# Index scores of a sparse-attention layer: rectified and weighted by the vector engine straight from the bank, summed by GpSimd

## The chip, the cores and the metric

The kernel runs on one core of a Trainium2 chip. The metric is the device time of one execution in microseconds (us). A core has a matrix engine (TensorE, PE in the rows; PEld is its weight load), a vector engine (VectorE, DVE), a scalar engine (ScalarE, ACT), GpSimd (POOL) and SyncE (SP), which here only issues transfers. Each works through its own queue in order and waits on semaphores. TensorE writes its products into PSUM banks of 512 float32 columns, from which the other engines take them.

## What is computed

The program is a whole decoder layer: input projection, two attention groups side by side, output projection, and a dense feed-forward part. The change touches the index scores of the first attention group, which choose 256 keys for each query:

```python
def dsa_mixer(q, k, v, iq, iw, ik):          # 8 index heads of 32 columns, 2048 keys
    def block(i):                            # a tile of 128 queries
        ...
        logits = jnp.einsum('bqhd,bsd->bqhs', iqb, ik)
        index = jnp.einsum('bqh,bqhs->bqs', iwb, jax.nn.relu(logits)) * idx_scale
        index = jnp.where(causal[None], index.astype(jnp.float32), -jnp.inf)
        _, sel = lax.top_k(index, topk)
        ...
```

So for each tile of 128 queries, head h gives a 128 x keys product, which is rectified, weighted by one number for each query and head, and added over the eight heads.

## The kernel before

The attention stage works on 16 query tiles. Its frame is a list of 716 steps. In step s TensorE makes the scores of one key tile for four heads (`score`, lines 1574, 1575 and, where there is a mask, 1577), ScalarE takes their exponential (`exps`, line 1691), and TensorE multiplies the exponentials of step s - 3 with the values (`pv`, line 1601). Score banks are a ring of three, exponentials a ring of four.

Between these stand side jobs, which a planner (class `Schedule`, by a table of costs) puts into `sides[s]`: `max` jobs (TensorE scans a 512-column chunk of scores, line 1539, and VectorE takes its largest value, line 1757), `prep` and `aug` jobs (transposes, taken by ScalarE) and `idx` jobs, which are the index scores. All side jobs share **three PSUM banks**: TensorE may write the bank of job r only when the reader of job r - 3 is done with it (`side_bank`). Every step has its place in the queue of each engine, and each engine's queue is written out in the order of the steps.

An `idx` job is a tile t, a head h and a chunk c of up to 512 keys; tiles 2 to 15 have 304 of them, in the order head by head. TensorE multiplies (line 1551), **ScalarE** rectifies the bank into a ring of four SBUF buffers, `relu` (line 1685), and **VectorE** weights the buffer and writes it (h = 0, line 1791) or adds it (line 1794) to the row of scores `index`. VectorE does that one step later than its other jobs, by a list `held`. The `idx` jobs of a tile stand together: mostly two to a step, in a stretch of 5 to 18 steps. In the trace these 14 stretches are easily found, from tile 2 at 501.6 us to tile 15 at 1802.5 us.

When a tile's scores are complete, a search of 24 counts finds the threshold of its 256 largest, while the next tile's stretch runs. One count is ScalarE's (line 1698); after each, **GpSimd** moves the threshold with three tiny instructions (lines 1397, 1399 and 1401, the second waits for the count), and ScalarE's next count waits for the third. GpSimd also adds the finished outputs (lines 1385, 1389), splits queries and keys into two parts (lines 1326, 1334 and others) and writes masks.

The names in the rows: `a_ps_side` are the three side banks, `a_ps_st` the score banks, `a_ps_o` the output banks, `a_index` and `shared` the score rows of odd and even tiles (`shared` also holds the ring and the exponentials), `a_iw` the weights, `a_tk` and `a_halves` the threshold's numbers, `a_junk_a` what a count writes, `a_q` what ScalarE takes from an `aug` job, `a_fin` and `a_oacc` a finished output and its sum, `a_nmax` and `a_junk_v` what the largest value's scan writes, `a_zd`, `a_q_hi`, `a_daug` a tile's queries and their two parts.

Of the kernel before, what the change touches and what calls it, by code (L numbers as in the profile page):

```python
# [26 lines left out]
ALU = mybir.AluOpType  # L27
ACT = mybir.ActivationFunctionType
AX = mybir.AxisListType

P = 128
# [644 lines left out]
CHUNK = 512  # L676
# [5 lines left out]
SIDE_BANKS = 3  # L682
PT_RING = 4
Q1_RING = 3
RELU_RING = 4
# [362 lines left out]
def attention_phase(nc, z, kc, vc, o_mix, begin, mix_in, mix_ld):  # L1048

    plan = Schedule()  # L1050
    quads, steps, sides = plan.quads, plan.steps, plan.sides
# [4 lines left out]
    side_no, scan_no, mask_no, relu_no, turn_no, evac_no, aug_no, set_no = {}, {}, {}, {}, {}, {}, {}, {}  # L1056
# [51 lines left out]
    with ExitStack() as ctx:  # L1108
# [19 lines left out]
        index, relu, p_t = begin.index, begin.relu, begin.p_t  # L1128
# [38 lines left out]
        iw = begin.iw  # L1167
# [17 lines left out]
        ps_side = [psum(f"a_ps_side{b}", CHUNK) for b in range(SIDE_BANKS)]  # L1185
# [5 lines left out]
        side_done = sem("a_side_done")  # L1191
# [4 lines left out]
        relu_done = sem("a_relu_done")  # L1196
# [114 lines left out]
        def _(pool):  # L1311
# [53 lines left out]
            def prep_gates(t):  # L1365
# [6 lines left out]
                pool.tensor_copy(iw[:, t % 4], zk[:, at:at + IDX_HEADS]).then_inc(gate_in, 1)  # L1372
                pool.tensor_copy(gate[:, t % 4], zk[:, at + 8:at + 32]).then_inc(gate_in, 1)

            def accumulate(n):
                kind, i, g = quads[n]
                pool.wait_ge(fin_done, n + 1)
                col = 256 * g + (0 if kind == "D" else 512 + 512 * (i % 2))
                dst = oacc[:, col:col + 256]
                if kind in "CD":  # L1380
                    busy = i - 1 if kind == "C" else i
                    if busy >= 1 and g == 0:

                        pool.wait_ge(out_done["N" if kind == "C" else "D"], 16 * busy)
                    pool.tensor_copy(dst, fin[:, n % 2]).then_inc(acc_done, 1)
                else:

                    pool.wait_ge(acc_done, n)
                    pool.tensor_tensor(dst, dst, fin[:, n % 2], ALU.add).then_inc(acc_done, 1)
# [52 lines left out]
            for s in range(S + PV_LAG + 1):  # L1442
                while waiting:
                    move_threshold(*waiting.pop(0))
                for n in finish_at.get(s, ()):
                    accumulate(n)
                for i, g in block_at.get(s, ()):
                    block_mask(i, g)
                for job in q_splits.get(s, ()):
                    prep_q(*job)  # L1450
                if s == plan.after("D", 0):
                    first_mask(1)
                if s in key_splits:
                    prep_keys(key_splits[s])
                    prep_gates(key_splits[s])
                if s in iq_splits:
                    prep_iq(iq_splits[s])
                for name, t, c in plan.chores[s]:
                    if name == "above":
                        below_part(t, c)  # L1460
                for m, c in enumerate(plan.counts[s]):
                    if m + 1 < len(plan.counts[s]):
                        move_threshold(*c)
                    else:
                        waiting.append(c)
# [171 lines left out]
        def _(act):  # L1637
# [36 lines left out]
                    act.wait_ge(st_done, plan.last[n - Q1_RING] + 1)  # L1674
                act.activation(q_1[:, n % Q1_RING, :, :], ps_side[side_no[("aug", n)] % SIDE_BANKS][:, :].rearrange("p (b k) -> p b k", b=4), ACT.Copy).then_inc(evac_done, 1)

            def rectify(job):
                _, t, h, c = job
                r = relu_no[job]
                w = min(CHUNK, (t + 1) * P - c * CHUNK)  # L1680
                act.wait_ge(side_done, scan_no[job] + 1)
                if r >= RELU_RING:

                    act.wait_ge(index_done, r - RELU_RING + 1)
                act.activation(relu[:, r % RELU_RING, 0:w], ps_side[side_no[job] % SIDE_BANKS][:, 0:w], ACT.Relu).then_inc(relu_done, 1)

            def exps(s):
                act.wait_ge(st_done, s + 1)
                if s >= PT_RING:
# [12 lines left out]
            for s in range(S):  # L1702
                for job in sides[s]:
                    if job[0] == "prep":
                        prep(job)
                    elif job[0] == "aug":
                        take_aug(job[1])
                    elif job[0] == "idx":
                        rectify(job)
                exps(s)  # L1710
                for t, m in plan.counts[s]:
                    count(t, m)

        @block.vector
        def _(dve):
# [62 lines left out]
            def index_unit(job):  # L1778
                _, t, h, c = job
                w = min(CHUNK, (t + 1) * P - c * CHUNK)  # L1780
                r = relu_no[job]
                dve.wait_ge(relu_done, r + 1)
                dst = index[t % 2][:, c * CHUNK:c * CHUNK + w]
                weight = iw[:, t % 4, h:h + 1]
                if h == 0 and c == 0:
                    dve.wait_ge(gate_in, 2 * (t + 1))
                if h == 0:
                    if t >= 4 and c == 0:

                        dve.wait_ge(mask_d_done, mask_d_value(t - 2))  # L1790
                    dve.tensor_scalar(dst, relu[:, r % RELU_RING, 0:w], weight, None, ALU.mult).then_inc(index_done, 1)
                else:
                    dve.wait_ge(index_done, relu_no[("idx", t, h - 1, c)] + 1)
                    dve.scalar_tensor_tensor(dst, relu[:, r % RELU_RING, 0:w], weight, dst, ALU.mult, ALU.add).then_inc(index_done, 1)

            def peak(t, c):

# [118 lines left out]
                settle()  # L1916
                dve.reciprocal(gate[:, t % 4], gate[:, t % 4]).then_inc(gate_done, 1)

            held = []
            for s in range(S + PV_LAG + 1):  # L1920
                before = len(held)
                for job in sides[s]:
                    if held and side_no[job] - side_no[held[0]] > SIDE_BANKS:
                        index_unit(held.pop(0))
                        before -= 1
                    if job[0] == "max":
                        mask(job)
                        if job == last_max[job[1]]:
                            set_aug(job[1])
                    elif job[0] == "idx":  # L1930
                        held.append(job)
                while before > 0:
                    index_unit(held.pop(0))
                    before -= 1
                for name, t, c in plan.chores[s]:
                    if name == "peak":
                        peak(t, c)
                    elif name == "set":
                        set_search(t)
                    elif name == "above":  # L1940
                        above_part(t, c)
                    elif name == "room":
                        find_room(t)
                    elif name == "rank":
                        rank(t, c)
                    else:
# [1200 lines left out]
```

## Time and profile before

| | |
|---|---|
| median of three executions | 3676.82 us (3675.75 to 3679.52) |
| the profiled execution | 3671.02 us, of which its span 3669.1 us |
| attention's steps | 463 to 2069 us of the span |
| busy in the span | PE 94%, DVE 65%, ACT 49%, POOL 33% |

The busy share of an engine is the share of the span in which at least one of its instructions ran. Matmuls overlap, so that a PE that is busy for 94% is not one at its peak. A row of the stretch view ends with the granted clock of TensorE as a share of 2.4 GHz (0.5 is 1.2 GHz).

### The profile page before, as it was taken

The page shows a single profiled execution, that of the slowest core. Times are in us where ns is not written, and L with a number is a line of the kernel's source. Part 1 is how long each engine was busy: PE and PEld are TensorE (multiplying, and loading weights), DVE is VectorE, ACT ScalarE, POOL GpSimd, SP SyncE. Part 2 cuts the span into 40 slices and gives each one's busy share as a digit, 9 for nine tenths or more (in the row PEclk, how much of TensorE's full clock was granted, in tenths as well). Part 3 has the DMA queues.
Part 4 walks back from the last instruction along what each step waited for, and adds up shares of the span by engine and source line. Part 5 has one row for each costly group of instructions (what it writes and reads, how often), then busy time and mean ns, then how long its engine had stood idle before and what let it go on. Part 6 is the DMA issues. An engine that isn't in the chain of part 4 may idle for free. (4 is left out here: it accounts for less than half of the span.)

```text
span 3669.1 us, 55672 instructions
## 1 busy us (share of the span) xinstructions
PE 3450.6 (94%) x19082; PEld 2956.4 (81%) x19082; DVE 2367.3 (65%) x4879; ACT 1796.6 (49%) x3058; POOL 1207.0 (33%) x1960
## 2 busy tenths in 40 slices
PE   6999879899999999999999899799999999999998
PEld 6999767678888878788878688588888788888876
DVE  8998366577676776677674354856554657665354
ACT  3443145677777677767856333433333333333232
POOL 5442134454443333333222033523221425332031
PEclk9999899999999999999999999899999999999999
DMA  4344310000000000000000255332224542322444
GB/s 157 128 147 154 81 28 24 24 17 20 14 17 17 10 17 8 17 8 5 10 7 27 92 150 178 109 115 89 80 84 172 174 147 92 104 95 87 141 138 171
DMA packets 189699, 289.61 MB, mean 79 GB/s; under 512 B 33394, under 2 KB 129778, under 8 KB 189426
## 3 DMA queue, kind: packets, MB, share of 16 engines
q1 hardware_dynamic: 185300, 285.11, 23.5%
q8 instruction: 150, 2.46, 0.3%
q10 hardware_dynamic: 4128, 1.05, 0.1%
q14 instruction: 121, 0.99, 0.1%
HBM read 211.15 MB, written 74.97 MB: 78 GB/s over the span
## 5 line engine op out<-in xcount | busy, mean ns | idle before, releaser
L1691 ACT ACTIVATE shared<-a_ps_st 128x512 f32<-128x512 f32 x716 | 437.1, 614 | 285.1 <-PE a_ps_st L1577 147.4
L2802 PE MATMUL f_ps<-f_x_four,f_w_hi 128*128 128x512 f32 x1408 | 437.6, 392 | 11.6 <-DVE f_w_lo L2940 11.6
L2802 PE MATMUL f_ps<-f_x_three,f_w_hi 128*128 128x512 f32 x1056 | 325.4, 389 | 1.7 <-DVE f_w_lo L2940 1.7
L2802 PEld LDWEIGHTS f_ps<-f_x_four,f_w_hi 128*128 128x128 f32 x1408 | 266.6, 190 | 68.3 <-DVE f_w_lo L2940 13.2
L1601 PEld LDWEIGHTS a_ps_o<-a_vsl,shared 128*128 128x128 f32 x2176 | 293.2, 198 | 19.1 <-DVE a_fin L1908 0.7
L1399 POOL TENSOR_SCALAR a_tk<-a_tk,a_halves 128x1 f32<-128x1 f32 x336 | 106.0, 315 | 581.2 <-ACT a_junk_a L1698 579.6
L1601 PEld LDWEIGHTS a_ps_o<-a_dv,shared 128*128 128x128 f32 x2176 | 286.1, 194 | 12.0
L1601 PE MATMUL a_ps_o<-a_vsl,shared 128*128 128x65 f32 x2176 | 284.8, 275 | 0.0
L1601 PE MATMUL a_ps_o<-a_dv,shared 128*128 128x65 f32 x2176 | 277.1, 271 | 0.0
L2802 PE MATMUL f_ps<-f_x_four,f_w_lo 128*128 128x512 f32 x704 | 275.8, 392 | 0.0
L2835 PE MATMUL f_ps<-f_w_hi 128*128 128x512 f32 x680 | 265.7, 391 | 4.8 <-DVE f_w_lo L2949 4.8
L2945 DVE TENSOR_TENSOR f_w_lo<-shared,f_w_hi 128x1024 fp32r<-128x1024 f32 x85 | 117.6, 1384 | 229.8 <-ACT f_w_hi L2873 229.8
L2835 PE MATMUL f_ps<-f_w_lo,f_w_hi 128*128 128x512 f32 x680 | 264.7, 389 | 0.0
L2835 PE MATMUL f_ps<-f_w_hi,f_w_lo 128*128 128x512 f32 x680 | 264.6, 389 | 0.0
L1698 ACT ACTIVATE a_junk_a<-a_index,a_tk 128x512 bf16<-128x512 f32 (+6 forms) x168 | 231.7, 1379 | 64.1 <-DVE a_halves L1814 35.8
L2861 ACT ACTIVATE f_w_hi<-f_st 128x512 fp32r<-128x512 f32 x176 | 110.6, 631 | 308.0 <-PE f_ps L2802 281.0
L325 PE MATMUL p_ps<-pw_hi,px_hi 128*128 128x384 f32 (+1 forms) x672 | 225.1, 335 | 30.4 <-DVE pw_lo L434 29.9
L1698 ACT ACTIVATE a_junk_a<-shared,a_tk 128x384 bf16<-128x384 f32 (+6 forms) x168 | 213.6, 1272 | 70.9 <-POOL a_tk L1401 41.4
L2873 ACT ACTIVATE f_w_hi<-shared 128x1024 fp32r<-128x1024 f32 x85 | 90.2, 1061 | 319.1 <-PE f_ps L2835 305.3
L2802 PEld LDWEIGHTS f_ps<-f_x_three,f_w_hi 128*128 128x128 f32 x1056 | 198.0, 188 | 43.5 <-DVE f_w_lo L2940 2.6
L325 PE MATMUL p_ps<-pw_lo,px_hi 128*128 128x384 f32 (+1 forms) x672 | 224.3, 334 | 0.0
L325 PE MATMUL p_ps<-pw_hi,px_lo 128*128 128x384 f32 (+1 forms) x672 | 224.3, 334 | 0.0
(378 smaller groups left out, 8818.6 us busy)
## 6 DMA issues: line engine op xcount, KB each, us to landing
shared<-in_w_down SPq DMA_DIRECT2D x88, 512.0 KB, 3.4
px_raw<-in_x_t SPq DMA_DIRECT2D x48, 512.0 KB, 4.6
shared<-in_w_gate SPq DMA_DIRECT2D x44, 512.0 KB, 4.9
shared<-in_w_up SPq DMA_DIRECT2D x44, 512.0 KB, 4.8
g_scratch<-shared SPq DMA_DIRECT2D x22, 1024.0 KB, 7.5
shared<-g_scratch SPq DMA_DIRECT2D x88, 256.0 KB, 3.5
z_scratch<-p_z SPq DMA_DIRECT2D x16, 768.0 KB, 4.1
o_scratch<-a_oacc SPq DMA_DIRECT2D x32, 256.0 KB, 2.1
```

The source lines that it names most:

```text
L325: mm = pe.matmul(bank[n % 8][:, 0:w], xs[:, j, k * P:(k + 1) * P], ws[:, j, k, 0:w], start=(k == 0 and i == 0), stop=(j not in (0, 3) and ...
L1399: last = mine(pool.tensor_scalar(moved, cnt, (t + 1) * P - 2 * TOPK + 0.5, halves[:, m:m + 1], ALU.is_le, ALU.mult))
L1601: mm = pe.matmul(ps_o[n % 2][:, h * cols:(h + 1) * cols], p_t[:, s % PT_RING, h * P:(h + 1) * P], v, start=(j == 0 and h == 0), stop=(j == ...
L1691: act.activation(p_t[:, s % PT_RING, :], ps_st[s % ST_BANKS][:, :], ACT.Exp, scale=SCALE).then_inc(exp_done, 1)
L1698: act.activation(junk_a[:, 0:w], index[t % 2][:, 0:w], ACT.Sign, bias=thr, scale=-1.0, accum_out=cnt).then_inc(counted, 1)
L2802: mm = pe.matmul(out[:, :], w[:, j, k * P:(k + 1) * P], x_part(j, x)[:, k], start=(k == 0 and i == 0), stop=(k == 3 and i == 2))
L2835: mm = pe.matmul(acc(G, a)[:, :], x[:, s + 2, cols], w[:, s + half, :], start=(f == 0 and i == 0), stop=(f == FT - 1 and i == 2))
L2861: act.activation(slot(w_hi, j), source(m, j), ACT.Copy).then_inc(hi_done, 1)
L2873: act.activation(down_w(G, F, False), raw[:, 2 * (F % 2)].rearrange("p (a n) -> p a n", a=2), ACT.Copy).then_inc(hi_done, 1)
L2945: dve.tensor_tensor(down_w(G, F, True), raw[:, 2 * (F % 2)].rearrange("p (a n) -> p a n", a=2), down_w(G, F, False).bitcast(F32), ALU.subt ...
```

## The change

ScalarE's part of an `idx` job is gone (`rectify`). VectorE takes its place at the bank: one instruction, max with zero and times the weight, from PSUM into the `relu` ring, or for h = 0 into `index` itself (`index_unit`). It does so at the job's own place in the queue, without the list `held`. The adding is GpSimd's: `index_sum`, one instruction for each of the 266 jobs with h > 0, in the queue one step after the job, behind the threshold's moves and ahead of everything else of that step. A wait for the ring (job r needs the sum of job r - 4) moves from ScalarE to VectorE. The planner's tables are as they were. TensorE's and SyncE's queues have the same instructions in the same order.

```diff
+            def index_sum(job):
+                _, t, h, c = job
+                w = min(CHUNK, (t + 1) * P - c * CHUNK)
+                r = relu_no[job]
+                pool.wait_ge(relu_done, r + 1)
+                if h == 0:
+                    pool.sem_inc(index_done, 1)
+                    return
+                dst = index[t % 2][:, c * CHUNK:c * CHUNK + w]
+                pool.wait_ge(index_done, relu_no[("idx", t, h - 1, c)] + 1)
+                pool.tensor_tensor(dst, dst, relu[:, r % RELU_RING, 0:w], ALU.add).then_inc(index_done, 1)
...
                 while waiting:
                     move_threshold(*waiting.pop(0))
+                for job in sides[s - 1] if s else ():
+                    if job[0] == "idx":
+                        index_sum(job)
                 for n in finish_at.get(s, ()):
                     accumulate(n)
...
-            def rectify(job):
...
-                act.activation(relu[:, r % RELU_RING, 0:w], ps_side[side_no[job] % SIDE_BANKS][:, 0:w], ACT.Relu).then_inc(relu_done, 1)
...
-                dve.wait_ge(relu_done, r + 1)
-                dst = index[t % 2][:, c * CHUNK:c * CHUNK + w]
-                weight = iw[:, t % 4, h:h + 1]
+                dve.wait_ge(side_done, scan_no[job] + 1)
...
-                    dve.tensor_scalar(dst, relu[:, r % RELU_RING, 0:w], weight, None, ALU.mult).then_inc(index_done, 1)
-                else:
-                    dve.wait_ge(index_done, relu_no[("idx", t, h - 1, c)] + 1)
-                    dve.scalar_tensor_tensor(dst, relu[:, r % RELU_RING, 0:w], weight, dst, ALU.mult, ALU.add).then_inc(index_done, 1)
+                if h and r >= RELU_RING:
+
+                    dve.wait_ge(index_done, r - RELU_RING + 1)
+                dst = relu[:, r % RELU_RING, 0:w] if h else index[t % 2][:, c * CHUNK:c * CHUNK + w]
+                dve.tensor_scalar(dst, ps_side[side_no[job] % SIDE_BANKS][:, 0:w], 0.0, iw[:, t % 4, h:h + 1], ALU.max, ALU.mult).then_inc(relu_done, 1)
```

GpSimd's queue near the end of tile 13's stretch, before: a move of the threshold (three rows), then the split of the next queries.

```order
L1397 TENSOR_TENSOR a_tk<-a_tk,a_halves 128x1 [waits a_thr_moved]
L1399 TENSOR_SCALAR a_tk<-a_tk,a_halves 128x1 [waits a_counted]
L1401 TENSOR_TENSOR a_tk<-a_tk 128x1 [waits a_pool_own]
L1326 CAST a_q_hi<-a_zd 128x1024 [waits a_zD_ld,a_group_turned]
L1334 TENSOR_TENSOR a_daug<-a_zd,a_q_hi 128x8x64 [waits a_pool_own,a_group_turned]
```

The same place after the change (lines are those of the changed file):

```order
L1409 TENSOR_TENSOR a_tk<-a_tk,a_halves 128x1 [waits a_thr_moved]
L1411 TENSOR_SCALAR a_tk<-a_tk,a_halves 128x1 [waits a_counted]
L1413 TENSOR_TENSOR a_tk<-a_tk 128x1 [waits a_pool_own]
L1385 TENSOR_TENSOR a_index<-a_index,shared 128x256 [waits a_index_done,a_relu_done]
L1385 TENSOR_TENSOR a_index<-a_index,shared 128x512 [waits a_index_done,a_relu_done] x3
L1326 CAST a_q_hi<-a_zd 128x1024 [waits a_zD_ld,a_group_turned]
L1334 TENSOR_TENSOR a_daug<-a_zd,a_q_hi 128x8x64 [waits a_pool_own,a_group_turned]
```

Four sums now stand between a move and what followed it, and the next move stands behind them.

VectorE's queue in tile 15's stretch, before: the jobs wait for the ring's buffer (`a_relu_done`), and some stand behind the first scans of the jobs that follow.

```order
L1791 TENSOR_SCALAR a_index<-shared,a_iw 128x512 [waits a_relu_done] x3
L1794 SCALAR_TENSOR_TENSOR a_index<-shared,a_iw,a_index 128x512 [waits a_index_done,a_relu_done] x15
L1895 RECIPROCAL a_rsum<-a_ps_o 128x4 [waits a_pv_done]
L1903 TENSOR_TENSOR a_rgate<-a_rsum,a_gate 128x4 [waits a_vec]
L1908 TENSOR_TENSOR a_fin<-a_ps_o,a_rgate 128x256 [waits a_acc_done,a_vec]
L1794 SCALAR_TENSOR_TENSOR a_index<-shared,a_iw,a_index 128x512 [waits a_index_done,a_relu_done] x10
L1757 ISA a_junk_v,a_nmax<-a_ps_side,a_win_b 128x512 [waits a_masked,a_side_done]
```

After the change:

```order
L1795 TENSOR_SCALAR a_index<-a_ps_side,a_iw 128x512 [waits a_side_done] x3
L1795 TENSOR_SCALAR shared<-a_ps_side,a_iw 128x512 [waits a_index_done,a_side_done] x17
L1896 RECIPROCAL a_rsum<-a_ps_o 128x4 [waits a_pv_done]
L1904 TENSOR_TENSOR a_rgate<-a_rsum,a_gate 128x4 [waits a_vec]
L1909 TENSOR_TENSOR a_fin<-a_ps_o,a_rgate 128x256 [waits a_acc_done,a_vec]
L1795 TENSOR_SCALAR shared<-a_ps_side,a_iw 128x512 [waits a_index_done,a_side_done] x11
L1760 ISA a_junk_v,a_nmax<-a_ps_side,a_win_b 128x512 [waits a_masked,a_side_done]
```

The jobs wait for the bank (`a_side_done`) and for GpSimd's sums (`a_index_done`), and all of them stand ahead of the scans that follow.

## Rows read from the trace of the kernel before

**Rows 1.** Stretch view, tiles 6 to 15; engine busy us (instructions), clock, DMA
```profile
core 0: us, PE busy (x) PEld busy (x) DVE busy (x) ACT busy (x) POOL busy (x), PEclk, DMA share, GB/s
...
1530.80:1568.50 37.70, 37.01 (x246) 30.71 (x244) 21.34 (x39) 37.30 (x70) 10.36 (x26) 1.00 0.06 19
...
sum 304.40, PE 297.46 PEld 244.25 DVE 184.13 ACT 298.96 POOL 112.27; mean PE 29.75 PEld 24.42 DVE 18.41 ACT 29.90 POOL 11.23
```

**Rows 2.** Stretch view, sum of the four stretches of tiles 2 to 5
```profile
sum 94.80, PE 74.42 PEld 62.20 DVE 53.27 ACT 65.06 POOL 50.99; mean PE 18.60 PEld 15.55 DVE 13.32 ACT 16.27 POOL 12.75
```

**Rows 3.** Timeline of PE in tile 14's stretch: start, duration, first score matmul of two steps
```profile
1677.93 0.40 PE L1574 MATMUL a_ps_st<-a_dq,a_k_t 128*128 128x512 f32 x1
...
1679.92 0.40 PE L1574 MATMUL a_ps_st<-a_dq,a_k_t 128*128 128x512 f32 x1
```

**Rows 4.** Waits of PE, 463 to 2069 us: us in total, times, longest
```profile
PE a_ps_side L1539 <- DVE a_nmax L1757: 22.2, 31, 2.9
PE a_ps_side L1539 <- ACT a_q L1675: 10.7, 14, 2.0
...
PE a_ps_side L1551 <- ACT a_q L1675: 6.4, 2, 5.9
...
PE a_ps_side L1539 <- ACT shared L1685: 5.2, 5, 1.9
PE a_ps_side L1551 <- ACT shared L1685: 4.5, 9, 1.3
```

**Rows 5.** ScalarE's groups by shape: count, busy us, mean ns, idle before
```profile
L1685 ACT ACTIVATE shared<-a_ps_side 128x512 f32<-128x512 f32 x224 | 137.0, 670 | 7.3 <-PE a_ps_side L1551 6.5
...
L1685 ACT ACTIVATE shared<-a_ps_side 128x384 f32<-128x384 f32 x32 | 17.3, 547 | 2.1 <-DVE shared L1794 1.5 <-PE a_ps_side L1551 0.5
...
L1685 ACT ACTIVATE shared<-a_ps_side 128x256 f32<-128x256 f32 x24 | 10.5, 439 | 0.0
...
L1685 ACT ACTIVATE shared<-a_ps_side 128x128 f32<-128x128 f32 x24 | 8.2, 343 | 0.1
```

**Rows 6.** VectorE's groups by shape: the weighted add of odd tiles
```profile
L1794 DVE SCALAR_TENSOR_TENSOR a_index<-shared,a_iw,a_index 128x512 f32<-128x512 f32 x112 | 89.5, 829 | 34.5 <-ACT shared L1685 33.4
```

**Rows 7.** Line 1743, VectorE from a bank: ns min/median/max
```profile
L1743 DVE TENSOR_REDUCE a_nmax<-a_ps_side x32: 676/690/693, 460.3 to 1718.3; 128x4 f32<-128x512 f32 x32
```

**Rows 8.** GpSimd: line 2717 by shape (mean ns); lines 2717, 1389, 1397: min/median/max
```profile
L2717 POOL TENSOR_TENSOR f_st<-f_st,shared 128x512 f32<-128x512 f32 x44 | 65.4, 1486 | 182.7 <-DVE f_w_lo L2940 182.7
...
L2717 POOL TENSOR_TENSOR f_st<-f_st,shared x44: 1267/1296/2282, 2319.0 to 3375.9; 128x512 f32<-128x512 f32 x44
...
L1389 POOL TENSOR_TENSOR a_oacc<-a_oacc,a_fin x64: 717/731/1252, 488.5 to 2022.7; 128x256 f32<-128x256 f32 x64
...
L1397 POOL TENSOR_TENSOR a_tk<-a_tk,a_halves x336: 182/190/748, 538.2 to 1970.4; 128x1 f32<-128x1 f32 x168
```

**Rows 9.** GpSimd's groups by shape in tile 13's stretch
```profile
L1397 POOL TENSOR_TENSOR a_tk<-a_tk,a_halves 128x1 f32<-128x1 f32 x7 | 3.3, 466 | 0.5
...
L1389 POOL TENSOR_TENSOR a_oacc<-a_oacc,a_fin 128x256 f32<-128x256 f32 x1 | 1.2, 1170 | 1.5 <-DVE a_fin L1908 1.5
```

**Rows 10.** Timeline of tile 13's stretch: its fifth product, then a threshold's move
```profile
1535.17 0.39 PE L1551 MATMUL a_ps_side<-a_ik,a_iq 128*128 128x512 f32 x1
...
1536.34 0.29 POOL L1399 TENSOR_SCALAR a_tk<-a_tk,a_halves 128x1 f32<-128x1 f32 x1 [3.39 <-ACT a_junk_a L1698]
...
1536.72 0.19 POOL L1401 TENSOR_TENSOR a_tk<-a_tk 128x1 f32<-128x1 f32 x1
```

**Rows 11.** Timeline at tile 5's stretch: a count that waits, and PE
```profile
711.52 0.83 ACT L1698 ACTIVATE a_junk_a<-shared,a_tk 128x640 bf16<-128x640 f32 x1 [1.34 <-POOL a_tk L1401]
...
713.07 0.77 PE L1551 MATMUL a_ps_side<-a_ik,a_iq 128*128 128x512 f32 x1 [5.95 <-ACT a_q L1675]
```

**Rows 12.** Stretch view, two stretches without idx jobs
```profile
1000.00:1040.00 40.00, 35.08 (x245) 30.08 (x245) 32.15 (x110) 25.55 (x47) 18.35 (x41) 1.00 0.07 21
1860.00:1900.00 40.00, 35.62 (x184) 28.40 (x183) 35.11 (x90) 16.86 (x24) 9.62 (x19) 0.83 0.04 13
```

More of the change, by code:

```diff
@@ L1675, in take_aug @@
                 act.activation(q_1[:, n % Q1_RING, :, :], ps_side[side_no[("aug", n)] % SIDE_BANKS][:, :].rearrange("p (b k) -> p b k", b=4), ACT.Copy).then_inc(evac_done, 1)
-            def rectify(job):
[L1678 to L1684, printed above, removed]
-                act.activation(relu[:, r % RELU_RING, 0:w], ps_side[side_no[job] % SIDE_BANKS][:, 0:w], ACT.Relu).then_inc(relu_done, 1)
             def exps(s):
@@ L1707, in _ @@
                         take_aug(job[1])
-                    elif job[0] == "idx":
-                        rectify(job)
                 exps(s)
@@ L1781, in index_unit @@
                 r = relu_no[job]
-                dve.wait_ge(relu_done, r + 1)
-                dst = index[t % 2][:, c * CHUNK:c * CHUNK + w]
-                weight = iw[:, t % 4, h:h + 1]
+                dve.wait_ge(side_done, scan_no[job] + 1)
                 if h == 0 and c == 0:
                     dve.wait_ge(gate_in, 2 * (t + 1))
-                if h == 0:
-                    if t >= 4 and c == 0:
+                    if t >= 4:
                         dve.wait_ge(mask_d_done, mask_d_value(t - 2))
-                    dve.tensor_scalar(dst, relu[:, r % RELU_RING, 0:w], weight, None, ALU.mult).then_inc(index_done, 1)
-                else:
-                    dve.wait_ge(index_done, relu_no[("idx", t, h - 1, c)] + 1)
-                    dve.scalar_tensor_tensor(dst, relu[:, r % RELU_RING, 0:w], weight, dst, ALU.mult, ALU.add).then_inc(index_done, 1)
+                if h and r >= RELU_RING:
+                    dve.wait_ge(index_done, r - RELU_RING + 1)
+                dst = relu[:, r % RELU_RING, 0:w] if h else index[t % 2][:, c * CHUNK:c * CHUNK + w]
+                dve.tensor_scalar(dst, ps_side[side_no[job] % SIDE_BANKS][:, 0:w], 0.0, iw[:, t % 4, h:h + 1], ALU.max, ALU.mult).then_inc(relu_done, 1)
             def peak(t, c):
@@ L1917, in gates @@
                 dve.reciprocal(gate[:, t % 4], gate[:, t % 4]).then_inc(gate_done, 1)
-            held = []
             for s in range(S + PV_LAG + 1):
-                before = len(held)
                 for job in sides[s]:
-                    if held and side_no[job] - side_no[held[0]] > SIDE_BANKS:
-                        index_unit(held.pop(0))
-                        before -= 1
                     if job[0] == "max":
@@ L1930, in _ @@
                     elif job[0] == "idx":
[L1931 to L1934, printed above, removed]
+                        index_unit(job)
                 for name, t, c in plan.chores[s]:
```

## The prediction

> **What bounds the kernel now.** I read the view by stretches first, since the change acts only where `idx` jobs stand. In the ten stretches of tiles 6 to 15, 304.4 us together, ScalarE is busy for 298.96 us and PE for 297.46; VectorE has 184.13 and GpSimd 112.27 [rows 1]. Two engines are full there. Which of them a faster partner would help, the timeline of PE tells: the first score matmuls of two neighbouring steps start at 1677.93 and 1679.92, so a step with a mask and two `idx` jobs takes about 2.0 us [rows 3]. All its matmuls follow each other without a gap, so that PE sets this pace and ScalarE just keeps up. The waits say the same from the other side: in the whole of attention PE waits for the rectification 5.2 + 4.5 us, and for the `a_q` copy, which stands behind other work in ScalarE's queue, 10.7 + 6.4 us; its largest wait is for VectorE's scans, 22.2 us [rows 4]. ScalarE's full queue therefore costs PE some 27 us at most, 0.7% of the execution, though the removed work is far larger.
>
> **What is removed.** From ScalarE: 224 + 32 + 24 + 24 = 304 rectifications, 137.0 + 17.3 + 10.5 + 8.2 = 173 us [rows 5]. Nearly all of it stood beside PE's work, so its worth is the wait above, not its length. From VectorE: the weighted adds, 829 ns a chunk of 512 [rows 6], and their wait for the ring.
>
> **VectorE's new instruction.** No row shows a max-and-multiply from a bank. Bounds: VectorE's reduction of a 128x512 bank takes 690 ns [rows 7], the weighted add that goes away 829 ns [rows 6]. I take 0.69, since both read one bank and the output is of little weight. Two of them need 1.4 us of a 2.0 us step, at 829 ns 1.7 us; either way VectorE does not become the bound in a stretch, and the two ends differ by nothing in the sum.
>
> **GpSimd's new instruction.** This is the term that decides. The same form, a sum in place of 128x512 float32, stands in the feed-forward stage: least 1267 ns, median 1296, mean 1486 [rows 8]. With 256 columns it is 731 [rows 8]. I take 1.27 us (the rows' fast value, since VectorE's work in the stretch changes as told below), 0.73 for 256, and on the line between them 1.00 for 384 and 0.46 for 128. How many: a tile's chunks by seven heads. Over tiles 6 to 15 that is 175 sums of 512, 21 of 384, 14 of 256 and 14 of 128: 222.3 + 21.0 + 10.2 + 6.4 = 260 us.
>
> GpSimd's other work in these stretches takes 112.27 us [rows 1], and much of that is blocking: in tile 13's stretch the threshold's first instruction takes 466 ns and the output's sum 1170 [rows 9], against medians of 190 and 731 over the attention stage [rows 8]. Such long ones stand beside the weighted adds, which go. With each instruction at its usual length, tile 13's 10.36 us [rows 1] become about 7.2; the same share of the whole leaves 77 us, 35 less. The dependent instructions of a move stand about 0.09 us apart (1536.34 + 0.29 to 1536.72 [rows 10]), twice in each of some 70 moves: 13 us.
>
> The rule that bears on this blocking is in the Trainium skill, "SBUF — State Buffer", section "Who interferes with whom": VectorE and GpSimd share a port, and a VectorE instruction with two SBUF inputs shuts out a GpSimd instruction that reads SBUF, while one with a single SBUF input or a bank does not. By it the new VectorE instruction blocks nobody and the weighted add did, which the rows bear out; were it otherwise, the other work would stay at 112 and the sum below rise by 35 us.
>
> **The sum over the ten stretches.** GpSimd needs 260 + 77 + 13 = 350 us. It has 304.4, less the first eighth of each stretch, since jobs of head 0 need no sum (38, of which other work uses 11), less the lag of the first sum: tile 13's fifth product starts at 1535.17, and GpSimd ends a move that stands ahead of its sum at 1536.91 [rows 10], 1.7 us; I take 2.0, ten times, 20. What it may still owe when PE leaves the stretch is to be added. The ring holds four jobs and the banks three, but the steps that follow use the banks for scans, behind the last `idx` jobs in VectorE's queue; I take five sums, 5 x 1.16 (260 us by 224) = 5.8 us, ten times, 58. So 304.4 - 38 + 11 - 20 + 58 = 315, and 350 - 315 = 35 us are missing. They are paid as PE's waits: VectorE waits for the ring (`a_index_done`), behind it stand the `idx` jobs that hold the three banks, the scans and the `a_fin` that PE's and GpSimd's next output wait for; PE then waits for a bank at its next side job. Behind GpSimd's wait for VectorE (`a_relu_done`) stand the threshold's moves, for which ScalarE's next count waits.
>
> **Tiles 2 to 5.** Sums: 21 x 1.27 + 7 x (1.00 + 0.73 + 0.46) = 42 us. With the 50.99 of other work that is 93 of 94.8 us [rows 2], and the other work shrinks, so on average GpSimd gets by. Counts are dense there, though, and a move that comes late is dear: at 711.52 ScalarE's count had waited 1.34 us for the move, and PE, behind the same ScalarE queue, 5.95 us [rows 11]. One more such wait, or this one gone, is +6 or -6; I take nothing. About half of the waits for the rectification (9.7 us [rows 4]) lie in these tiles or behind them and go: -5 us.
>
> **Elsewhere** nothing changes: TensorE's and SyncE's orders are the same, and behind attention no queue has an edit. The last scores of tile 15 come a few us later, which its search has room for.
>
> Sum: 35 - 5 = +30 us on an execution of 3671.02 us (a span of 3669.1 and 1.9 around it), which is 3701. The profiled execution lies 5.8 us under the median; on the median the forecast is **3707 us**.
>
> **Rivals.**
> 1. *ScalarE's relief wins* (faster). If a sum costs less or GpSimd may owe more, the ring never fills, and PE gets its 27 us of waits for ScalarE back: 3650. For it: ScalarE is full in every stretch. Against it: the 350 us. The point that decides is the 35 us: a sum of 1.11 us in place of 1.27, or eight sums owed in place of five. On a page this price stands: the Trainium skill, "GPSIMD Engine Reference", section "3.1 Elementwise — side-by-side cycle accounting", gives 4497 ns for a two-input sum of 2048 float32 columns. An estimate by that page is a quarter of it, 1.12 us for 512, and with it the missing time would be nearly nothing; the rows at 512 columns say 1.27.
> 2. *Nothing moves.* Relief and missing time cancel, or GpSimd drains during steps that other waits stretch anyway: 3677, give or take 7.
> 3. *The clock falls too* (slower still). PE's new gaps, about 0.25 us in each of 142 steps, may cost it the full clock. In two windows with PE busy for nearly the same 35 of 40 us, the granted clock is 1.00 in one and 0.83 in the other [rows 12], so the trace does not settle it. At 1.2 GHz a step takes 4 us in place of 2.0; were a fifth of the 142 steps so, +55 us: 3760.
>
> **How the numbers follow.** The forecast has 0.52, the relief 0.22, no change 0.14, the clock 0.12. About 0.2% (7 us) is what a measurement of this kernel can tell from no change. Faster 0.22, same 0.14, slower 0.52 + 0.12 = 0.64. The range: a sum at its mean in the feed-forward stage, 1.49 us [rows 8], would add 224 x 0.19 = 43 us or so, two sums more or less owed are 23 us, the lag by one us 10, the other work unshrunk 35. From 3707 these reach 3684 to 3750; on the low side the range takes in most of the relief, on the high side part of the clock: 3655 to 3757.
>
> **What the profile would show.** Right: in the stretches GpSimd is nearly always busy and no longer VectorE's and ScalarE's follower; its sums take about 1.27 us, VectorE idles before the new instruction until GpSimd's sum; PE waits for VectorE's new line, 20 to 40 us in total; the stretches of tiles 11 to 15 are each 3 to 5 us longer, the steps between them unchanged; ScalarE's busy time falls by some 173 us. Wrong: if VectorE hardly waits for GpSimd and the stretches keep their length or shrink, it is rival 1 or 2, and the sums' duration tells which term failed; if the granted clock of the stretches falls under 1.00, it is rival 3. A new wait of ScalarE's counts for the moves outside tiles 2 to 5 would be a cost that I left out.

## Result: slower, by three times the forecast

The changed kernel takes 3766.93 us (3764.37 to 3769.55) where the kernel before, with a fourth execution, has a median of 3676.28: a ratio of 1.0247, 95% interval 1.0229 to 1.0265, 90 us more. The forecast was 30 us more. The direction held; the size did not, and the time lies above the range.

Section 1 of the profile, busy us of each engine, before and after:

```profile
span 3669.1 us, 55672 instructions
PE 3450.6 (94%) x19082; PEld 2956.4 (81%) x19082; DVE 2367.3 (65%) x4879; ACT 1796.6 (49%) x3058; POOL 1207.0 (33%) x1960
```
```profile
span 3767.6 us, 55635 instructions
PE 3514.4 (93%) x19082; PEld 2999.9 (80%) x19082; DVE 2374.5 (63%) x4879; ACT 1677.8 (45%) x2754; POOL 1448.6 (38%) x2226
```

So of the 98.5 us that the span grew, PE idles for 253.2 - 218.5 = 34.7 us, and for 63.8 us it is *busy longer with the same 19082 matmuls*. The first number is the kind of cost that the prediction worked out; the second is nearly all TensorE's clock, as the rows below show. The split is one of PE's time, not of causes: the clock falls because PE pauses, and a slower PE waits less.

The stretch view of the ten stretches of tiles 6 to 15, of which [rows 1] show the like of before (their sum and tile 13):

```profile
core 0: us, PE busy (x) PEld busy (x) DVE busy (x) ACT busy (x) POOL busy (x), PEclk, DMA share, GB/s
...
1353.10:1388.50 35.40, 32.04 (x177) 24.92 (x177) 20.23 (x35) 18.27 (x28) 30.02 (x43) 0.90 0.06 19
1474.90:1518.70 43.80, 38.63 (x232) 30.51 (x231) 21.57 (x38) 23.12 (x36) 34.50 (x52) 0.95 0.05 16
1609.80:1651.80 42.00, 38.72 (x246) 31.03 (x244) 24.23 (x39) 26.03 (x39) 33.06 (x49) 1.00 0.06 17
1747.20:1789.60 42.40, 39.73 (x248) 31.78 (x248) 25.02 (x39) 25.77 (x37) 34.15 (x46) 1.00 0.04 10
1894.60:1936.10 41.50, 37.47 (x222) 29.31 (x222) 24.45 (x38) 23.54 (x32) 34.11 (x43) 1.00 0.02 8
sum 358.00, PE 319.31 PEld 254.18 DVE 195.07 ACT 202.03 POOL 285.88; mean PE 31.93 PEld 25.42 DVE 19.51 ACT 20.20 POOL 28.59
```

The sum went from 304.4 to 358.0 us. PE idles in it for 358.0 - 319.3 = 38.7 us against 6.9 before, 32 us more, where the prediction had 35 missing. In the last three lines, tiles 13 to 15, the clock stays at 1.00, and each stretch is about 4 us longer (37.7 to 42.0 for tile 13), as forecast. In tiles 11 and 12 the clock is 0.90 and 0.95, and they are 6 and 9 us longer.

A small part of PE's longer busy time is not the clock. The stretches of tiles 14 and 15 before the change:

```profile
1665.30:1703.20 37.90, 37.54 (x247) 30.95 (x247) 21.41 (x38) 37.69 (x68) 11.72 (x24) 1.00 0.04 11
1802.50:1839.90 37.40, 35.36 (x222) 28.68 (x222) 22.37 (x38) 36.55 (x63) 7.26 (x19) 1.00 0.02 8
```

With tile 13 (37.01 in [rows 1], 38.72 after) PE is busy 6.0 us longer in these three, at a clock of 1.00 before and after. Why is not shown.

The early four stretches, tiles 2 to 5 [rows 2]:

```profile
501.10:527.50 26.40, 19.46 (x93) 15.84 (x93) 14.77 (x47) 5.37 (x9) 14.66 (x24) 0.74 0.16 48
583.70:603.60 19.90, 17.62 (x99) 14.61 (x98) 15.91 (x42) 9.10 (x22) 13.43 (x29) 0.83 0.00 1
659.70:684.80 25.10, 21.97 (x145) 18.03 (x145) 13.83 (x37) 14.19 (x32) 20.30 (x47) 1.00 0.16 48
720.60:755.60 35.00, 25.39 (x134) 20.32 (x133) 13.53 (x30) 19.72 (x42) 24.48 (x58) 0.81 0.06 19
sum 106.40, PE 84.43 PEld 68.80 DVE 58.05 ACT 48.38 POOL 72.88; mean PE 21.11 PEld 17.20 DVE 14.51 ACT 12.10 POOL 18.22
```

94.8 became 106.4 us; PE's idle time 20.4 became 22.0, its busy time 74.4 became 84.4. PE hardly waits longer; the clock is at 0.74 to 0.83 in three of the four.

What VectorE and PE wait for (us, times, longest), 463 to 2170 us:

```profile
DVE shared L1795 <- POOL shared L1385: 63.8, 71, 3.7
DVE shared L1795 <- POOL a_index L1385: 62.8, 73, 3.2
...
PE a_ps_side L1566 <- DVE shared L1795: 34.4, 35, 3.7
PE a_ps_side L1554 <- DVE a_nmax L1760: 21.8, 25, 3.3
PE a_ps_side L1554 <- DVE shared L1795: 13.6, 12, 3.5
```

Line 1385 is GpSimd's sum, 1795 VectorE's new instruction, 1566 the index product, 1554 the scan's product. VectorE waits 126.6 us for the ring, and PE 48.0 us for VectorE. The second of PE's two lines on VectorE's line 1795 is the scans behind a stretch, which find their bank held by a job that still waits for a sum.

How a pause then costs the clock is seen at the end of tile 10's stretch. The timeline (start, duration; in brackets the wait ahead):

```profile
1252.44 1.04 POOL L1326 CAST a_q_hi<-a_zd 128x1024 fp32r<-128x1024 f32 x1
...
1253.64 1.26 POOL L1334 TENSOR_TENSOR a_daug<-a_zd,a_q_hi 128x512 f32<-128x512 f32 x1 [0.17 <-POOL a_q_hi L1326]
...
1254.87 2.21 POOL L1385 TENSOR_TENSOR shared<-shared 128x384 f32<-128x384 f32 x2
1255.96 0.75 DVE L1795 TENSOR_SCALAR shared<-a_ps_side,a_iw 128x512 f32<-128x512 f32 x1 [2.75 <-POOL shared L1385]
1256.77 0.44 PE L1566 MATMUL a_ps_side<-a_ik,a_iq 128*128 128x384 f32 x1 [2.78 <-DVE shared L1795]
```

GpSimd makes the next queries' split (2.4 us) ahead of two sums, VectorE waits 2.75 us for the ring, PE 2.78 us for VectorE. And the stretch view of the same place, three pieces:

```profile
1248.00:1258.00 10.00, 6.46 (x36) 4.44 (x35) 4.25 (x7) 3.28 (x6) 9.66 (x15) 1.00 0.00 0
1258.00:1271.60 13.60, 13.52 (x50) 11.24 (x50) 5.61 (x21) 5.01 (x8) 7.11 (x13) 0.50 0.01 2
1271.60:1281.00 9.40, 9.40 (x68) 8.14 (x68) 4.90 (x15) 5.08 (x9) 0.48 (x2) 1.00 0.00 1
```

Behind the pause PE is busy throughout for 13.6 us at half speed, with 50 matmuls, where at full speed 9.4 us hold 68. Time at half speed in attention, added up over the records of the granted clock, rose from 143 to 256 us. Half of the additional 113 us, 56, is what PE loses by it, close to the 63.8 us of longer busy time, and closer with the 6 us at full clock taken off. In the kernels of the experiments, too, half of the change in half-speed time is within 12 us of the change in PE's busy time. (The Trainium skill, "TensorE: Matmul & The Clock Gate", section "HAM oscillation — how this bites in real kernels", reckons the cost of low-clock time in the same way; this trace agrees, 56 against 64 us.)

### The profile page after: what moved, and what is told of

Read it like the earlier page. It is cut to its first block and busy times, and to the rows that moved or that the text cites. A ratio compares the mean times of both kernels' runs of the same rounds, so it can differ in the third digit from the quotient of the medians.

```text
span 3767.6 us, 55635 instructions
## 1 busy us (share of the span) xinstructions
PE 3514.4 (93%) x19082; PEld 2999.9 (80%) x19082; DVE 2374.5 (63%) x4879; ACT 1677.8 (45%) x2754; POOL 1448.6 (38%) x2226
## 5 line engine op out<-in xcount | busy, mean ns | idle before, releaser
L1696 ACT ACTIVATE shared<-a_ps_st 128x512 f32<-128x512 f32 x716 | 422.9, 595 | 443.6 <-PE a_ps_st L1592 296.5
L1616 PEld LDWEIGHTS a_ps_o<-a_dv,shared 128*128 128x128 f32 x2176 | 301.6, 203 | 12.8
L1795 DVE TENSOR_SCALAR shared<-a_ps_side,a_iw 128x512 f32<-128x512 f32 (+3 forms) x285 | 192.2, 681 | 183.9 <-POOL shared L1385 63.8
L1616 PE MATMUL a_ps_o<-a_dv,shared 128*128 128x65 f32 x2176 | 290.8, 280 | 0.0
```

The lines of the kernel that those rows point to most:

```text
L1616: mm = pe.matmul(ps_o[n % 2][:, h * cols:(h + 1) * cols], p_t[:, s % PT_RING, h * P:(h + 1) * P], v, start=(j == 0 and h == 0), stop=(j == ...
L1696: act.activation(p_t[:, s % PT_RING, :], ps_st[s % ST_BANKS][:, :], ACT.Exp, scale=SCALE).then_inc(exp_done, 1)
L1795: dve.tensor_scalar(dst, ps_side[side_no[job] % SIDE_BANKS][:, 0:w], 0.0, iw[:, t % 4, h:h + 1], ALU.max, ALU.mult).then_inc(relu_done, 1)
```

## Experiments

Each ratio is against the kernel before on the same chip (medians there of 3668.91 to 3676.29 us). "PE idle" is the span less PE's busy time in the profile, "half speed" the time at 1.2 GHz in attention, from 437 us of the span on.

| kernel | us | ratio (95%) | PE busy | PE idle | half speed |
|---|---|---|---|---|---|
| before | 3676.28 | 1 | 3450.6 | 218.5 | 143 |
| after | 3766.93 | 1.0247 (1.0229 to 1.0265) | 3514.4 | 253.2 | 256 |
| sum32 | 3664.55 | 0.9973 (0.9964 to 0.9983) | 3459.6 | 203.8 | 184 |
| sum384 | 3718.57 | 1.0111 (1.0092 to 1.0131) | 3483.4 | 234.2 | 218 |
| scalar_rect | 3813.88 | 1.0386 (1.0366 to 1.0405) | 3513.4 | 287.7 | 256 |
| sums_first | 3766.72 | 1.0249 (1.0231 to 1.0268) | 3512.1 | 251.6 | 263 |
| ring3 | 3792.19 | 1.0319 (1.0296 to 1.0341) | 3526.0 | 261.7 | 280 |
| early_old | 3746.70 | 1.0207 (1.0182 to 1.0231) | 3495.2 | 249.7 | 215 |
| pause_ends | 3747.09 | 1.0199 (1.0182 to 1.0216) | 3499.1 | 245.3 | 246 |
| pause_ends3 | 3713.31 | 1.0113 (1.0093 to 1.0134) | 3479.0 | 232.6 | 201 |
| pause_short | 3691.10 | 1.0045 (1.0029 to 1.0061) | 3454.0 | 234.7 | 140 |
| two_heads | 3666.94 | 0.9980 (0.9970 to 0.9989) | 3451.1 | 217.7 | 143 |
| three_heads | 3699.34 | 1.0068 (1.0045 to 1.0090) | 3467.4 | 231.4 | 184 |
| head0 | 3673.46 | 1.0011 (1.0000 to 1.0021) | 3452.8 | 217.8 | 154 |

The last three columns are of one profiled execution each. The granted clock over the whole span is known of every execution and says the same: 0.956 to 0.959 in the changed kernel, 0.967 to 0.973 in the kernel before, 0.957 to 0.959 in pause_ends, 0.970 to 0.974 in pause_short.

### Is it the sums?

**sum32**, against the changed kernel:

```diff
-                pool.tensor_tensor(dst, dst, relu[:, r % RELU_RING, 0:w], ALU.add).then_inc(index_done, 1)
+                pool.tensor_tensor(dst[:, 0:32], dst[:, 0:32], relu[:, r % RELU_RING, 0:32], ALU.add).then_inc(index_done, 1)
```

> The changed kernel, with each of GpSimd's sums made over 32 columns in place of a chunk's 128 to 512 (the rest of the chunk's index then lacks heads 1 to 7); the same instructions, waits and order. Theory A (GpSimd's sums come too late, the ring of four stays full, VectorE and behind it PE wait, and the granted clock halves behind PE's longer pauses): a sum falls from about 1.27 us to some 0.3, so the 90 us that the change cost go, and part of the 27 us for which PE waited for ScalarE comes on top: 3640 to 3680, half-speed clock in attention back from 256 us to 110 to 150. Theory B (the order on VectorE, which now holds the banks in the order of the jobs, costs the time, the sums nothing): it stays at 3740 to 3770.

All of the cost goes, and 0.27% more. PE's waits for the new line fall from 48.0 us to 3.9:

```profile
PE a_ps_side L1566 <- DVE shared L1795: 2.0, 3, 0.8
...
PE a_ps_side L1554 <- DVE shared L1795: 1.9, 1, 1.9
```

This is also nearly the price of the relief by itself: PE idles 14.7 us less than before the change, not the 27 us of [rows 4], and is busy 9 us longer, with 184 us at half speed against 143. Why the clock is lower there, with fewer waits, no run shows.

**sum384** has `w = min(w, 384)` ahead of the sum.

> The changed kernel with no sum longer than 384 columns (the last 128 columns of each full chunk lack heads 1 to 7): 175 sums in the ten stretches fall from about 1.27 to 1.00 us, 47 us less for GpSimd, more than the 35 us that the prediction's sum found missing. If GpSimd's total is what is short (theory A1), the shortage goes and most of the cost with it: 3660 to 3690. If it is the lag of each sum, behind the move whose count ScalarE has yet to make, and every sum's length is paid in part (theory A2), the cost falls in proportion: sum32 took 0.97 us off a sum for 102 us, so 0.27 us give 28: 3730 to 3745.

It gives 48 us back, between the two theories. Line 1386 is the sum here (ns min/median/max), and 1385 in the changed kernel and in sum32:

```profile
L1386 POOL TENSOR_TENSOR shared<-shared x133: 448/1001/1072, 521.4 to 1751.7; 128x384 f32<-128x384 f32 x112, 128x128 f32<-128x128 f32 x21
```
```profile
L1385 POOL TENSOR_TENSOR shared<-shared x133: 447/1268/1337, 519.5 to 1795.3; 128x512 f32<-128x512 f32 x84, 128x384 f32<-128x384 f32 x28, 128x128 f32<-128x128 f32 x21
```
```profile
L1385 POOL TENSOR_TENSOR shared<-shared x133: 243/251/263, 521.1 to 1702.6; 128x32 f32<-128x32 f32 x133
```

The first 0.27 us off a full sum bring 48 us, the next 0.75 us another 54. The gain flattens, as a shortage should, but PE still idles 15.7 us more than before where the sum of the prediction, 47 us shorter, left no shortage. So GpSimd's supply is less than that sum said, by the terms gone through below.

**scalar_rect** gives the bank back to ScalarE. With this and the kernels of heads below, each head has a letter: A as before; V from the bank into `index` on VectorE; G from the bank into the ring on VectorE, added by GpSimd; R as here. The semaphores count each kind of event by itself.

```diff
+HEAD_WAY = "ARRRRRRR"
...
+                if way == "R":
+                    dve.tensor_scalar(ring, ring, weight, None, ALU.mult).then_inc(flow["weigh"][0], 1)
```

> GpSimd's part alone: ScalarE rectifies from the bank into the ring as in the kernel before, VectorE multiplies by the weight in the ring (in place; for head 0 straight into the index), GpSimd makes the sums as in the changed kernel. Theory A (GpSimd's sums): the shortage is the same, the ring is held longer since three engines touch each slot, and there is no relief of ScalarE: 3760 to 3820, half-speed clock at 230 us or more. Theory B (the bank held in VectorE's order): banks are freed by ScalarE again, so the cost is gone: 3670 to 3700.

Theory A. With ScalarE freeing the banks the cost does not go, it is 47 us worse than the change; and sum32, in which VectorE holds the banks as in the change, has none of the cost. The ring is held from ScalarE's rectification to GpSimd's sum, and now PE waits for ScalarE (line 1718 is the rectification):

```profile
PE a_ps_side L1585 <- ACT shared L1718: 52.3, 59, 3.6
...
PE a_ps_side L1573 <- ACT shared L1718: 14.0, 10, 3.9
```

### What in GpSimd's queue?

**ring3**: `RELU_RING = 3` in place of 4.

> The changed kernel with a ring of three slots in place of four, nothing else. By the prediction's sum GpSimd may then owe one sum less at the end of a stretch, 1.16 us, in ten stretches 12 us. With theory A (the ring is what VectorE waits for, and PE's pauses cost the clock too, 74 us for 29 us of pauses in the run with pauses alone): 12 to 31 us more: 3778 to 3798. If the banks and not the ring hold VectorE (theory D): no change, 3760 to 3772.

25 us more, 8.5 of them idle time of PE: the ring is what VectorE runs against, and a slot is worth twice what the prediction's sum gave it (12 us). A larger ring was not tried.

**sums_first** puts `index_sum` ahead of the threshold's moves in each step:

```diff
+                for job in sides[s - 1] if s else ():
+                    if job[0] == "idx":
+                        index_sum(job)
                 while waiting:
                     move_threshold(*waiting.pop(0))
-                for job in sides[s - 1] if s else ():
-                    if job[0] == "idx":
-                        index_sum(job)
```

> The changed kernel with GpSimd's sums of a step put ahead of the threshold's move of the same step, not behind it. No sum then waits for ScalarE's count, but the move comes up to two sums, 2.5 us, later, and ScalarE's next count with it. Theory A2 (the sums' lag behind the count): PE's waits for the new line of VectorE fall from 48 to some 25 us, GpSimd is busy for over 90% of the stretches of tiles 10 to 15 and the time is 3710 to 3745; ScalarE's waits for the moves grow from 120 to over 150 us. Theory A1 (GpSimd's total work is short): the same work, no gain: 3755 to 3790.

The time is unchanged. PE's waits for the new line fall from 48.0 to 35.8 us:

```profile
PE a_ps_side L1566 <- DVE shared L1795: 22.0, 20, 3.5
PE a_ps_side L1554 <- DVE shared L1795: 13.8, 11, 2.7
```

But PE's idle time in all hardly falls (251.6 against 253.2 us). ScalarE's counts now wait longer for the moves, what stands behind them on ScalarE comes late, and PE's waits for ScalarE's copies `a_nq` and `a_dq` rise by 7 us. The line of ScalarE's waits, of the kernel before, the changed kernel and this one:

```profile
ACT a_junk_a L1698 <- POOL a_tk L1401: 69.6, 67, 4.2
```
```profile
ACT a_junk_a L1703 <- POOL a_tk L1413: 120.6, 100, 6.2
```
```profile
ACT a_junk_a L1703 <- POOL a_tk L1413: 174.6, 118, 6.4
```

Whichever stands first in GpSimd's queue, the other is late: one queue serves two clients that both wait.

**early_old** leaves tiles 2 to 5 as before:

```diff
+HEAD_WAY = "VGGGGGGG"
...
+def way_of(t, h):
+    return "A" if t < 6 else HEAD_WAY[h]
```

> The changed kernel for tiles 6 to 15 alone; tiles 2 to 5 run as in the kernel before. The prediction put the early tiles at nothing. In the trace of the changed kernel the four early stretches are 11.5 us longer together, and the steps behind tile 4 and ahead of tile 5 some 10 more. Theory A (these are the early share of the same cost): 3738 to 3755. If the early tiles' loss is given back later in any case: 3760 to 3772.

The early tiles cost 15 us by the ratios, 20 by the medians. PE idles 3.5 us less than in the changed kernel and is busy 19.2 us less: their cost is nearly all clock.

### Does a pause cost the clock?

**pause_ends** is the kernel before, with a VectorE that is late ten times and nothing else:

```diff
+            stretch_end = {}
...
+            pause_at = [s + 2 for s in stretch_end.values()]
             for s in range(S + PV_LAG + 1):
                 before = len(held)
+                if s in pause_at:
+                    for n in range(5):
+                        mine(dve.tensor_reduce(idle[:, n:n + 1], win_b[:, 0:W_TILES * P], AX.X, ALU.max))
```

> The kernel before with ten pauses of VectorE and nothing else: five reductions of 128x640 to one column (an estimate of 0.8 us each from the 677 ns of 128x512, 4.0 us in all), ahead of its masks two steps after the last idx job of each of tiles 6 to 15. It measures what a late VectorE costs behind a stretch. PE should wait some 2 to 3 us more at each place, 20 to 30 us in all. Theory A (the clock halves behind a pause of PE of 1.3 us or more, as behind all 20 falls in the kernel before): half-speed clock in attention rises by 50 to 100 us, PE's busy time by 25 to 50, and the time by 45 to 80: 3720 to 3760. Theory C (the clock falls for another reason, and a pause costs its length): PE's busy time stays, 3695 to 3710.

PE's waits for the scans, of which [rows 4] have 22.2:

```profile
PE a_ps_side L1540 <- DVE a_nmax L1758: 51.0, 43, 3.4
```

28.8 us of waits (26.8 of PE's idle time in all) cost 1.99%, 73 us: PE is also busy 48.5 us longer. No sum of GpSimd and no ring has a part in it.

**pause_ends3** has `range(3)`.

> The kernel before with ten pauses of VectorE as in the run with five reductions, but of three: 3 x 0.808 us as measured there, 2.4 us. Five of them, 4.04 us, made PE wait 28.8 us more for the scans, 2.9 at each place, so 1.15 us of a pause is covered; three should make it wait 1.3 us at each, 13 us. Theory A (the clock halves behind a pause of PE that is long enough): some of the ten pauses cost the clock, the time is 3692 to 3720. Theory C (a pause costs its length): 3685 to 3692.

```profile
PE a_ps_side L1540 <- DVE a_nmax L1758: 36.8, 43, 2.9
```

14.1 us of idle time and 28.4 us of longer busy time: 1.13%, 41 us.

**pause_short** spreads as much idle time in other places:

```diff
+            stretch = {}
...
+            pause_at = {s for x in stretch.values() for s in range(x[0] + 2, x[-1] + 1, 3)}
...
+                if s in pause_at:
+                    pe.wait_ge(exp_done, s)
                 if s < S:
                     score(s)
```

> The kernel before with short pauses of PE: in every third step of the stretches of tiles 6 to 15, some 45 steps, PE waits before its score matmuls for the exponential of the step just before, in place of the one three steps before. In the trace of the kernel before that exponential ends 0.2 to 1.3 us behind the start of the score matmuls in most of these steps, so the pauses come to some 20 to 35 us, none over 1.5 us. Theory A (long pauses cost the clock, short ones their length): half-speed clock in attention stays within 20 us of the 143 us of the kernel before, PE's busy time within 10 us of its 3451, the time 3690 to 3712. Theory E (it is the sum of the pauses that the clock follows): as in the run with ten long pauses, half-speed clock near 245 us and 3730 to 3750.

Line 1574 is the score matmul with the new wait:

```profile
PE a_ps_st L1574 <- ACT shared L1699: 18.8, 25, 1.7
```

25 waits of 0.75 us in the mean. PE idles 16.2 us more than in the kernel before, 2 us more than in pause_ends3, yet half-speed time stays at 140 us, PE's busy time grows by 3.4 us and the time by 0.45%, 16 us (22 by the medians). So the total of the pauses does not decide. That it is their length is the likely reason: pause_ends3 has 12 waits more and 14.6 us more than [rows 4], 1.2 us each; of pause_short's own waits only one, of 1.5 us, is followed by a fall; and the pause of 2.78 us shown above, which cost the clock, lies inside a stretch too. But the two kernels also differ in where the pauses stand: behind the stretches other waits stand close by, inside them few. In the traces pauses of 2 us and more are nearly always followed by a fall of the clock (11 of 12 in the kernel before), those of about 1 us mostly not (2 of 15 from 0.9 to 1.3 us there); a sharp border is not shown.

### Is there a better share?

**two_heads**, **three_heads** and **head0**:

```diff
+HEAD_WAY = "VAAAAAAG"
```

> The change for two of eight heads: head 0 goes from the bank straight into the index on VectorE (no sum is needed), head 7 from the bank into the ring on VectorE and is added by GpSimd; heads 1 to 6 run as in the kernel before (ScalarE rectifies, VectorE makes the weighted add). Theory A: GpSimd has a seventh of the sums, 32 in the ten stretches, some 40 us, for which it has room (304 less 112 us); ScalarE loses a quarter of 173 us, and PE gets part of its 27 us back: 3655 to 3680. Theory B: a quarter of the jobs are held in VectorE's order, so about a quarter of the cost: 3690 to 3705.

```diff
+HEAD_WAY = "VAAGAAAG"
```

> Three of eight heads the new way: head 0 from the bank straight into the index, heads 3 and 7 from the bank into the ring and added by GpSimd, the others as in the kernel before. GpSimd's sums in the ten stretches: 64, some 74 us, for which it has room. ScalarE loses three eighths of 173 us, 65. Theory A: no shortage, somewhat more relief than the 6.5 us of two heads: 3655 to 3668. Against it: the weighted add of head 4 waits for GpSimd's sum of head 3; if that is late, VectorE's queue stands, and it is 3675 to 3700.

```diff
+HEAD_WAY = "VAAAAAAA"
```

> Head 0 alone the new way, from the bank straight into the index on VectorE; heads 1 to 7 as in the kernel before, GpSimd makes no sum. ScalarE loses an eighth of its rectifications, 173 / 8 = 22 us, VectorE a multiplication from the ring of 0.49 us for one from the bank of some 0.7. If the gain of the run with two heads (6.5 us) comes from ScalarE's relief, half of it is here: 3668 to 3674. If the weighted add that waits for its ring slot costs VectorE the order: 3676 or more.

Two heads give the one version that beats both kernels, by 0.2% (interval 0.11 to 0.30%). The kernel before itself has medians of 3673.39 and 3668.91 us in two comparisons on the same chip, so this gain is near the least that can be told apart. Its profile does not show where it lies: PE idles 0.8 us less and is busy 0.5 us longer than in the kernel before, in one profiled execution each, so the cause stays open. Head 0 alone changes nothing. With three heads, for which GpSimd should have room (64 sums, some 74 us), the time rises by 0.7%: now ScalarE's rectification comes late, for which PE waits 18.4 us against 4.5 in [rows 4]:

```profile
PE a_ps_side L1585 <- ACT shared L1718: 18.4, 20, 3.0
```

I had expected VectorE's queue to stand. Why ScalarE is late (its ring slot waits for sums on two engines) was only argued.

## Why the prediction was wrong

**Right: the mechanism; its price in part by luck.** PE idles 34.7 us more; the sum said 35 - 5 = 30. But the ten stretches grew by 53.6 us where the sum had 35: its terms were wrong by 24 and 12 us one way and 12 and 5 the other, and 22 of the 53.6 us show as a PE that is busy longer, not idle. How much PE would have waited at full clock no run shows. The terms, one by one:
- The sums: 1.27 us forecast [rows 8], medians 1.268 and 1.276 measured. From tile 6 on they take 254.7 us; the forecast was 260. The three lengths above (1.27 at 512, 1.00 at 384, 0.25 at 32 columns) lie on a line of 2.1 ns a column with 0.18 us ahead. The 1.12 us estimated from the Trainium skill ("GPSIMD Engine Reference", section "3.1 Elementwise — side-by-side cycle accounting") did not hold for 512 columns, since scaling one long sum down leaves those 0.18 us out.
- GpSimd's other work in the ten stretches: 285.9 - 221.1 of sums = 64.8 us, forecast 77. The output's sum is 720 to 754 ns everywhere, where it took up to 1252 [rows 8]; a few of the threshold's moves still take long, up to 745 ns. By the Trainium skill, "SBUF — State Buffer", section "Who interferes with whom", a VectorE instruction with two SBUF inputs contends with a GpSimd instruction that reads SBUF; the weighted adds were of that kind, and this trace agrees.
- VectorE's new instruction: 0.69 us forecast, 0.75 for 512 columns. VectorE is busy for 195 of the 358 us, so the sum did not hang on it.
- What GpSimd still owes at a stretch's end: five sums, 58 us, forecast; measured 254.7 - 221.1 = 33.6 us of sums, three in a stretch. GpSimd's idle time in the stretches: 47 + 13 = 60 forecast, 358.0 - 285.9 = 72 measured. These were too hopeful by 24 and 12 us, and the shorter other work took 12 back. Of the 72 us, 56 lie ahead of each stretch's first sum (forecast 47) and 16 behind it (13). In tile 12's stretch 9.1 us are three waits of a move for ScalarE's count, all ahead of the tile's first sum, which starts 9.8 us into the stretch.
- The relief: 27 us forecast as the most, 14.7 us in sum32.
- ScalarE's busy time fell by 119 us, not 173: the rows' durations overlap each other, and busy time counts an overlap once. With the 304 rectifications taken out, the trace of the kernel before has 105 us less of it.

**Wrong: the sum has no term for the clock.** "The clock falls too" stood beside it as a rival with a chance of 0.12, where it is a consequence of the forecast itself: a PE that waits 48 us for VectorE, up to 3.7 us at once, has pauses of the kind that cost the clock. What the sum put at nothing measured 63.8 us of longer busy time, 56 of it by half-speed time. The rival's price, 55 us, is near that by luck: it was laid on the steps of the stretches, where only 22 of the 63.8 us came. The working went wrong in looking at the mean, "0.25 us in each of 142 steps"; short pauses cost little more than their length (pause_short, 0.75 us each). The pauses came few and long, in the one followed above where GpSimd's queue had the split ahead of the sums, and such pauses cost nearly three times their length: 42 us of span for 14 in pause_ends3, 75 for 27 in pause_ends.

It could have been read ahead. I compared two windows with equal busy time [rows 12] and left it open; what I did not do was to go to where the clock fell. In the trace of the kernel before every fall within the steps, 20 in all, stands at a pause of PE of 1.3 us or more. One of them, in three pieces; PE waits 3.06 us from 1226.63:

```profile
1219.70:1226.50 6.80, 6.31 (x45) 5.49 (x43) 5.88 (x17) 0.60 (x1) 1.29 (x2) 1.00 0.14 46
1226.50:1234.70 8.20, 5.14 (x22) 4.72 (x21) 7.73 (x23) 6.14 (x11) 4.95 (x12) 0.59 0.10 29
1234.70:1243.00 8.30, 8.30 (x59) 7.11 (x59) 3.05 (x10) 8.03 (x16) 3.99 (x10) 1.00 0.09 23
```

**Wrong with it: "elsewhere nothing changes" and tiles 2 to 5 at nothing.** Of the 34.7 us of idle time 32 lie in the ten stretches, 2 in the early four, 1 elsewhere: as forecast. Of the 63.8 us of longer busy time 22 lie in the ten, 10 in the early four and 32 elsewhere. TensorE's order is the same in both kernels, so they can be set side by side matmul by matmul: 26 of the 32 us lie within the 25 us behind the ten stretches, where PE makes the scans at half speed after waiting for the last sums, and there it idles no longer than before. What I took as free, five sums owed at the end of each stretch, was in part paid there. Tiles 2 to 5, put at nothing, cost 15 to 20 us (early_old).

**The signs named ahead.** PE's waits for the new line: 48.0 us, forecast 20 to 40. Tiles 13 to 15 longer by 4 us each: right; tiles 11 and 12 by 6 and 9, of which 3.7 and 3.6 are longer busy time at a clock of 0.90 and 0.95. The steps between unchanged: wrong. The clock under 1.00 in the stretches was named as the sign of rival 3, and in six of ten it is. GpSimd "nearly always busy" in the stretches: 286 of 358 us, 80%. A new wait of ScalarE's counts for the moves was named as a cost left out, and it came: 120.6 us against 69.6.

## What to carry to other kernels

Where PE is the bound, price a new wait by its single pauses and, as far as these runs show, by their length, not by their sum or mean: 27 us in a few long ones took 75 here, 16 us in short ones 16 to 22. Before forecasting, look up in the trace what PE did just before each fall of the granted clock, and ask whether the change makes more of that. And work that is moved to an engine with room on average lands in an in-order queue with others' urgent steps: a queue with two waiting clients can be put in another order and gain nothing.

## What the runs showed of the hardware

Two kernels with the same idle time of PE (232.6 and 234.7 us) differ by 22 us, for half-speed time of 201 and 140 us. GpSimd's sum of two float32 inputs over 128 partitions costs 0.18 us and 2.1 ns a column, from 32 to 512 columns (0.25 to 1.27 us). Durations of neighbouring ScalarE instructions overlap: what the rows give as 173 us was 119 us of busy time.
